# A two-layer hybrid trunk on one core: query rows and GpSimd products moved into the DeltaNet levels, unused products on TensorE, and the router with a stationary matrix

### What does this kernel compute?

```python
def _gated_delta_rule(q, k, v, g, beta, s0):
    ...
    decay = jnp.where(causal, jnp.exp(jnp.where(causal, diff, 0.0)), 0.0)
    kb = k * beta[..., None]
    A = jnp.where(strict, jnp.einsum('bnihk,bnjhk->bnhij', kb, k) * decay, 0.0)
    tmat = lax.linalg.triangular_solve(eye + A, eye, left_side=True, lower=True, unit_diagonal=True)
    ...
    qk = jnp.einsum('bnihk,bnjhk->bnhij', q, k) * decay
    ...
        v_new = u_c - jnp.einsum('bihk,bhkv->bihv', w_c, s)
        o = (jnp.einsum('bihk,bhkv->bihv', q_c * jnp.exp(gc_c)[..., None], s)
             + jnp.einsum('bhij,bjhv->bihv', qk_c, v_new))

def _moe(h, router_w, router_b, w_gate, w_up, w_down):
    s = jax.nn.sigmoid(jnp.einsum('btd,de->bte', h.astype(F32), router_w.astype(F32)))
    ...
```

### What does the change do?

In the head only the key rows are made (L725 keeps half its products), and only N is masked and exponentiated. The query rows follow after level 1 (x = 0) and level 2 (x = 1) into `bk[2]`; DVE adds their terms and ACT takes their exponentials a level later. POOL starts its four products per direction only when both first inverses U stand, and takes QK and the queries from the later exponential. The second product of a level moves from `bk[2]` to the upper half of `bk[1]`. `keep_busy` multiplies a 128x128 identity by 512 columns of the constants into a bank that nobody reads, eight times per step. The router keeps two 16-column pieces of `rw` stationary (32 columns in a quarter of the array, four quarters in turn), streams the 384 tokens past them, copies the result to SBUF and sums and turns it with three small products against a new constant, `fold16`.

```diff
+            def keep_busy(out, n):
+                for _ in range(n):
+                    mm(out, ident, cst[:, 0:512], start=True, stop=True)
...
-                        for n, row in enumerate((rowA, rowQ)):
-                            for h in range(H):
-                                last = mm(bk[n][:, h * P:(h + 1) * P],
-                                          pick_row(4 * x + h),
-                                          row[:, c * P:(c + 1) * P], start=True, stop=True)
+                        for h in range(H):
+                            last = mm(bk[0][:, h * P:(h + 1) * P], pick_row(4 * x + h), rowA[:, c * P:(c + 1) * P],
+                                      start=True, stop=True)
                         last.then_inc(bc_done, 1)
                     for a in range(4):
                         modulate_unit(STEP0[stp] + a, bank[6 + a // 2][:, a % 2 * 256:a % 2 * 256 + 256], range(KD))
+                    keep_busy(bank[5][:], 2)
                     for x, c, q, bk in both:
+                        if x:
+                            keep_busy(bank[5][:], 1)
                         pe.wait_ge(n_done, g * 6 + (q0 + x + 1))
...
+                    keep_busy(bank[1][:], 1)
+                    keep_busy(bank[4][:], 1)
                     for lv in range(LEVELS):
...
-                                last = mm(bk[2][:, h * 64:(h + 1) * 64], q["Tm"][:, h, :], q["Ys"][:, h, :],
+                                last = mm(bk[1][:, 256 + h * 64:320 + h * 64], q["Tm"][:, h, :], q["Ys"][:, h, :],
...
+                        if 1 <= lv < 3:
+                            x, c, q, bk = both[lv - 1]
+                            for h in range(H):
+                                last = mm(bk[2][:, h * P:(h + 1) * P], pick_row(4 * x + h), rowQ[:, c * P:(c + 1) * P],
+                                          start=True, stop=True)
+                            last.then_inc(bc_done, 1)
...
                             last.then_inc(ds_done, 1)
+                    keep_busy(bank[7][:], 3)
...
-                for t in range(NT):
-                    for k in range(KD):
-                        last = mm(bank[7][:, t * E:(t + 1) * E], hT[:, k, t * P:(t + 1) * P], rw[:, k, :],
-                                  start=(k == 0), stop=(k == KD - 1))
+                for k in range(KD):
+                    j, pair = 32 * (k % 4), rw[:, k - k % 2:k - k % 2 + 2, :].rearrange("p a e -> p (a e)")
+                    last = mm(bank[6][j:j + 32, 0:T], pair, hT[:, k, :], start=(k < 4), stop=(k >= 4))
...
+                        if t == 0 and half == 1:
+                            pe.wait_ge(logits_read, layer + 1)
+                            for u in range(NT):
+                                rows = mm(bank[7][:, u * E:(u + 1) * E], logits[:, u * P:(u + 1) * P], cc("fold16"),
+                                          start=True, stop=True)
...
-                        A(q["N"], q["N"], ACT.Exp)
-                        A(q["QK"], q["QK"], ACT.Exp)
-                        A(q["qe"].rearrange("p a b -> p (a b)"), bk[1][:], ACT.Exp).then_inc(exp_done, 1)
+                        act.wait_ge(arg_done, g * 12 + (2 * q0 + x + 1))
+                        A(q["N"], q["N"], ACT.Exp).then_inc(exp_done, 1)
...
+                        if 2 <= lv < 4:
+                            x = lv - 2
+                            q, bk = quad[x], bank[3 * x:3 * x + 3]
+                            act.wait_ge(arg_done, g * 12 + (2 * q0 + 2 + x + 1))
+                            A(q["QK"], q["QK"], ACT.Exp)
+                            A(q["qe"].rearrange("p a b -> p (a b)"), bk[2][:], ACT.Exp).then_inc(exp_done, 1)
...
+                act.wait_ge(router_done, 4 * layer + 1)
+                A(logits, bank[6][:, 0:T], ACT.Copy).then_inc(logits_read, 1)
...
+                        pool.wait_ge(u_done, g * 42 + (q0 * 7 + 2))
                         TT(q["kdec"], kTok[:, c], bc3(ecols[:, 3, c, 4 * x:4 * x + 4], P), ALU.mult)
...
+                        if 2 <= lv < 4:
+                            x, c, q, bk = both[lv - 2]
+                            dve.wait_ge(bc_done, g * 12 + (2 * q0 + 2 + x + 1))
+                            for h in range(H):
+                                last = STT(q["QK"][:, h, :], bk[2][:, h * P:(h + 1) * P],
+                                           cols[:, 0, c, 4 * x + h:4 * x + h + 1],
+                                           cc("neg_incl", x * P, x * P + P), ALU.add, ALU.add)
+                            last.then_inc(arg_done, 1)
```

More of the change, by code:

```diff
@@ L65 @@
 _C = [("ident", 128), ("ones", 1), ("neg_strict", 256), ("neg_incl", 256), ("pair", 256),
-      ("lev", 768), ("fold", 2), ("ehead", 32), ("sgn", 1), ("bwd", 1), ("eps", 1), ("neg1", 1), ("i16", 16),
+      ("lev", 768), ("fold", 2), ("fold16", 16), ("ehead", 32), ("sgn", 1), ("bwd", 1), ("eps", 1), ("neg1", 1), ("i16", 16),
       ("i4", 4), ("first", 16), ("place", 16)]
@@ L104, in constants @@
     put("fold", (j % 32 == np.arange(2)[None, :]).astype(np.float32))
+    put("fold16", (j % 32 == np.arange(16)[None, :] + 16 * (j // 32 % 2)).astype(np.float32))
     eh = np.zeros((P, H, 8))
@@ L293, in build @@
         upper, places = tk(P), tk(CAP)
+        logits = tk(T)
         own = tk.at[0]
@@ L411, in build @@
         router_sig = sem("router_sig")
+        logits_read = sem("logits_read")
         gate_done = sem("gate_done")
@@ L838, in experts @@
                                       hT[:, 4 * half + j, t * P:(t + 1) * P], ident)
+                        if t == 0 and half == 1:
[3 more added lines that the diff above has]
+                                          start=True, stop=True)
+                            rows.then_inc(router_done, 1)
                 last.then_inc(router_done, 1)
@@ L1327, in experts @@
             def experts(layer):
-                act.wait_ge(router_done, 3 * layer + 1)
+                act.wait_ge(router_done, 4 * layer + 1)
+                A(logits, bank[6][:, 0:T], ACT.Copy).then_inc(logits_read, 1)
+                act.wait_ge(router_done, 4 * layer + 2)
                 A(rt_s.rearrange("p a b -> p (a b)"), bank[7][:, 0:NT * E], ACT.Sigmoid).then_inc(router_sig, 1)
-                act.wait_ge(router_done, 3 * layer + 2)
+                act.wait_ge(router_done, 4 * layer + 3)
                 for t in range(NT):
@@ L1785, in _ @@
                     for x, c, q, bk in both:
-                        dve.wait_ge(bc_done, g * 6 + (q0 + x + 1))
+                        dve.wait_ge(bc_done, g * 12 + (2 * q0 + x + 1))
                         for h in range(H):
                             nc_ = cols[:, 0, c, 4 * x + h:4 * x + h + 1]
[L1789 to L1792, removed]
+                            last = STT(q["N"][:, h, :], bk[0][:, h * P:(h + 1) * P], nc_,
+                                       cc("neg_strict", x * P, x * P + P), ALU.add, ALU.add)
                         last.then_inc(arg_done, 1)
                     for x, c, q, bk in both:
-                        dve.wait_ge(exp_done, g * 6 + (q0 + x + 1))
+                        dve.wait_ge(exp_done, g * 12 + (2 * q0 + x + 1))
                         TT(q["N"], q["N"], Gs[:, c], ALU.mult).then_inc(n_done, 1)
@@ L1916, in route @@
                 L(TT(gates_, rt_a, bc3(rt_k, E), ALU.mult))
-                dve.wait_ge(router_done, 3 * layer + 3)
+                dve.wait_ge(router_done, 4 * layer + 4)
                 L(TT(rank[:, :, 0:E], bank[7][:, 64:64 + NT * E].rearrange("p (t e) -> p t e", t=NT), rt_m, ALU.mult))
```

5 lines of the change are left out of this document (2 added, 3 removed).

### Where does the old version spend its time?

How to read it: one execution, slowest core, us unless ns; L and a number is a source line. 1 busy time by engine, 2 the same in 40 slices (tenths; PEclk the granted TensorE clock), 3 DMA queues, 4 the chain that set the end, 5 groups by cost and what they waited for, 6 DMA issues and landing times.

```text
span 2020.4 us, 21014 instructions
## 1 busy us (share of the span) xinstructions
PE 1737.1 (86%) x7860; PEld 1099.6 (54%) x7860; DVE 569.1 (28%) x1293; ACT 454.8 (23%) x833; POOL 159.6 (8%) x188
## 2 busy tenths in 40 slices
PE   5799998897999989879599999669888877999984
PEld 3455677794556879755454333247666555433333
DVE  1564324523744343310400000045233232000002
ACT  2154412211544211110111111124333111111111
POOL 0010012200101021100000000102222001000001
PEclk8899867978998866789699999978999878999997
DMA  8122124131212244310559999640030254799982
GB/s 356 42 85 82 64 104 158 52 126 54 94 63 77 91 187 136 125 42 21 245 221 366 403 407 406 240 163 6 6 135 10 115 229 161 314 403 404 398 332 100
DMA packets 65335, 354.79 MB, mean 176 GB/s; under 512 B 7952, under 2 KB 8208, under 8 KB 28240
## 3 DMA queue, kind: packets, MB, share of 16 engines
q1 hardware_dynamic: 47888, 316.69, 39.8%
q10 hardware_dynamic: 13888, 24.13, 3.5%
q0 software_dynamic: 3456, 12.58, 1.7%
HBM read 331.87 MB, written 27.27 MB: 178 GB/s over the span
## 4 chain that ended last, share of the span: by engine, by line
PE 70%; DVE 11%; DMA 8%; ACT 5%; issue 4%; SPq 1%; ACTq 0%; DVEq 0%; POOL 0%; POOLq 0%
PE bank L660 10%; PE bank L881 7%; PE bank L899 4%; PE bank L761 4%; PE bank L932 4%; PE bank L820 4%; PE bank L745 4%; DMA work<-ws 4%; DMA ring<-ws 3%; PE bank L1086 3%; PE bank L944 2%; PE bank L1152 2%; PE bank L769 2%; PE bank L593 2%; PE bank L608 2%
## 5 line engine op out<-in xcount | busy, mean ns | idle before, releaser
L660 PE MATMUL bank<-hT,ring 128*128 128x384 f32 x768 | 265.9, 505 | 15.1 <-issue 10.4
L660 PEld LDWEIGHTS bank<-hT,ring 128*128 128x128 f32 x768 | 149.6, 198 | 122.9 <-issue 23.5
L1086 PE MATMUL bank<-hT,ring 128*128 128x384 f32 x256 | 92.7, 527 | 15.1 <-ACT work L1486 13.5
L881 PE MATMUL bank<-ring,work 128*128 128x512 f32 x192 | 90.5, 625 | 10.6 <-DMA ring<-ws 10.5
L1992 DVE TENSOR_TENSOR work<-bank,work 128x512 f32<-128x512 f32 x12 | 8.3, 694 | 305.7 <-PE bank L881 305.7
L761 PEld LDWEIGHTS bank<-work 128*128 128x128 f32 x576 | 88.2, 242 | 10.6 <-issue 10.6
L761 PE MATMUL bank<-work 128*128 128x64 f32 x576 | 92.9, 329 | 0.0
L820 PE MATMUL bank<-mix,ring 128*128 128x384 f32 x256 | 85.1, 496 | 8.7 <-DVE mix L1862 8.7
L881 PE MATMUL bank<-work 128*128 128x512 f32 x192 | 87.0, 605 | 6.3 <-DMA work<-ws 6.2
L587 PE MATMUL bank<-ring,small 128*32 128x256 f32 x768 | 75.2, 531 | 20.0 <-DMA ring<-ws 20.0
L1313 ACT ACTIVATE work<-bank 128x512 f32<-128x512 f32 x72 | 42.1, 597 | 218.8 <-PE bank L769 180.5
(11 more groups left out here) (349 smaller groups left out, 2565.0 us busy)
## 6 DMA issues: line engine op xcount, KB each, us to landing
ring<-ws SPq DMA_DIRECT2D x192, 1024.0 KB, 9.0
work<-ws SPq DMA_DIRECT2D x96, 1024.0 KB, 14.0
y_slots<-work ACTq DMA_DIRECT2D x24, 256.0 KB, 7.0
x_slots<-s_gla SPq DMA_DIRECT2D x22, 256.0 KB, 6.6
work<-x_slots ACTq DMA_DIRECT2D x40, 128.0 KB, 6.8
y_slots<-work ACTq DMA_DIRECT2D x40, 128.0 KB, 7.5
work<-x_slots ACTq DMA_DIRECT2D x16, 256.0 KB, 7.7
work<-lruw_in ACTq DMA_DIRECT2D x8, 256.0 KB, 2.9
```

The source lines that it names most:

```text
L660: last = mm(bank[b % 2][:, 0:T], w[:, b % 2, k, :], hT[:, k, :], start=(k == 0), stop=(k == KD - 1))
L881: last = mm(bank[2 + kind][:], xg[p % 2][:, k, :], w[:, k % 4, :], start=(k == 0), stop=(k == KD - 1))
L1086: last = mm(bank[2 * i + m][:, 0:T], w[:, m, k, :], hT[:, k, :], start=(k == 0), stop=(k == KD - 1))
```

### What were the times without the change?

| | |
|---|---|
| median of 3 runs (lowest to highest) | 2019.43 us (2017.17 to 2020.03) |
| the profiled execution | 2022.41 us |
| its span in the profile | 2020.4 us, 21014 instructions |
| mean granted TensorE clock | 0.874 of full speed |
| PE busy, DVE, ACT, POOL | 86%, 28%, 23%, 8% |
| chain that ended last | PE 70%, DVE 11%, DMA 8%, ACT 5% |

### What did the forecast say?

PE's own work and clock were taken to bound the levels. From 2022.4 us: head -13, clock -55, query rows +12, router -8 make 1958; less 3 for the median, 1955 us, range 1925 to 1998.

### Faster or slower?

New time over old: 0.965, so faster.

| | before | changed |
|---|---|---|
| median of the runs (lowest to highest) | 2018.3 us (2009.88 to 2020.03) | 1945.44 us (1942.86 to 1950.06) |
| ratio to before, 95% interval | | 0.965 (0.9615 to 0.9684) |
| span of the profiled execution | 2020.4 us | 1941.8 us |
| mean granted TensorE clock | 0.874 | 0.918 |
| six steps: heads, levels, tails, sum | 114.7, 263.1, 61.9, 439.8 us | 81.8, 224.9, 68.6, 375.3 us |

A second set of runs, on another chip, gave 0.9632 (0.9591 to 0.9672). Heads are counted from the first key row to level 0, levels from there to the first product with U and the state, tails on to the next step's key rows or the output sums: differences of starts in PE's timeline, summed over the six steps. So 64.5 of the 78.6 us lie in the DeltaNet steps. Heads gave 32.9, levels 38.2, and the tails took 6.7 back.

The account below looks back on a forecast made before the run.

Parts of the forecast that it names:

- The bound: In the six DeltaNet steps' levels, PE is busy 258 of 263 us; only its own work or clock can shorten them.
- The head, 2.1 us per step: From L725 to level 0, PE's need falls from 18.95 to 16.9 us, 13 us gained in all.
- modulation 5.08: Term in the head's sum: PE's modulation work there takes 5.08 us, counted as all at 2.4 GHz.
- The clock, 55 of 72 us: In the six steps' levels, 72 us are lost at 1.2 GHz, of which 55 come back.
- The query rows, 12 us: Moved into the levels, eight products per step add 1.95 us to PE's path, 12 us for six steps.
- The rival that they pull the clock down: Query rows after levels 1 and 2 drop the clock; levels 3 to 6 lose 17 to 19 us a step; 2058 us, chance 0.06.
- A fall behind the query rows: Sign of being wrong: the clock falls in a step's levels behind the query rows.
- the sign of being right: Levels of all six steps at 33 to 35 us plus 2 for query rows, granted clock above 0.93.
- The unused products: In head and step end: the price that replaces DVE's wait, 7.1 us of PE per step.
- POOL at nothing: Eight POOL products per step move into the levels; no cost taken, bound 18 us; only the tail might wait.
- The router, 8 us: Sixteen instructions 3.1, transposes 1.8, six small ones 1.3: together 6.2 us, a gain of 4.1 per layer, 8 in all.
- The page on transposes: Transposes count differently as PE-busy; this leans to the rival that the clock holds in half the steps, 1996 us, chance 0.14.

Follow-up runs that it names:

- The one-line run: The kernel before with one added wait: POOL starts its products only when both first inverses stand; 1932.6 us, ratio 0.959.
- The version with POOL's line and the router: The kernel before with POOL's later start (one line) and the new router, query rows in the head, no unused products; 1917.22 us, ratio 0.9478.
- the two runs that differ by them alone: Both the kernel before with POOL's later start and the new router: with unused products 1946.03 us, without them 1917.22 us.

### Why was the prediction right, and where its reasons were not?

The time came out within its range, 10 us under the forecast of 1955. By terms:

- **The bound.** Right: PE with its clock set the levels, and the two waits for DVE in the head preceded the fall. Two reasons were named for the wait, the masks for QK and POOL beside DVE's multiplications. The one-line run shows POOL to be the cause: 1.5 us each became 0.69, and both waits went, with all masks still in place.
- **The head, 2.1 us per step.** Mis-sized. With three products (2.67) ahead and 12.54 from the key rows on, a head takes 15.2 against 18.95, 3.7 less. The term that failed was "modulation 5.08", taken over from a stretch whose clock had just fallen behind 3.9 us of 8-row products. With half of these and dense products ahead the clock stayed, and it took 3.6. Heads and tails together gave 26 us where 13 were forecast, and that is more than the 10 us by which the forecast missed.
- **The clock, 55 of 72 us.** The 72 was too high. The version with POOL's line and the router, which has the old levels at 2.4 GHz, takes 197.7 us for all, so 263.1 - 197.7 = 65 was lost before. The estimate took half of all time at 1.2 GHz as lost, where a level with modulation goes from 10.84 to 5.82 us, a loss of 46%; that makes 67 of the 72. In the trace with the router alone the same levels lost 52. What came back is 51, the levels' 38 and 13 of query rows. I left 3 us per step, 18 in all; it was 13 in the two last steps together and 0.4 in each of the others.
- **The query rows, 12 us.** 1.08 from start to start for four products (the L785 rows above), 2.16 per step, 13 in all. The rival that they pull the clock down was right as a mechanism, in two of six steps instead of the four to five where it would have decided. A fall behind the query rows was named as a sign of being wrong, and it came; the windows of the other four steps, 36.0 to 36.1 us at 1.00, came out as the sign of being right.
- **The unused products.** Here the reasoning failed. I took them for the price that keeps the clock. They are a price: 30 us in the steps of the two runs that differ by them alone. They pay where a wait remains, as in the kernel before (ratio 0.9798). With the query rows in the head and POOL out of the way, PE has no long wait to fill, and the clock holds without them. In the changed kernel they win 16 us in the levels for 24 in heads and tails. That the sum came out although this reason failed is partly luck: their gain and their cost are only 8 us apart.
- **POOL at nothing.** Right: no tail waited for it, in any version.
- **The router, 8 us.** 5.0 and 5.8, 10.8 in all. In the first layer the sixteen instructions took 2.72 from start to start instead of 3.1, the six small ones 0.80 instead of 1.3.
- Steps and routers make 75.3 of 78.6 us. The other 3 lie elsewhere and their cause is open: the second profile of the changed kernel has the same steps and a span 5 us longer.
- **The page on transposes.** By the prediction's reading, its rule would have led nearer to 1996. In the version with POOL's line, L593's thin 1.8 us have eight transposes before and eight behind them, and the clock held; the version without unused products has the same neighbours, 0.83 us more of waiting, and fell. That doesn't show what transposes count for, and no run here separates them from products.

### What carries over to other kernels?

Before work is added to cover a wait, look at what stretches it: here two engines that ran beside each other made most of it, and one wait that kept them apart gave as much as the whole change. Price a stretch of TensorE at the clock that it will run at, not at the one of the old trace, and treat a stretch of 8-row products as a place where the clock may fall although PE is busy. Test each part of a composite change alone: of the four parts here two brought the gain, one did nothing beside them and one cost as much as it brought or more.

### What was not expected of the hardware?

DVE and POOL, both working from SBUF to SBUF, alternated: while both had work, each DVE multiplication took 1.3 to 1.75 us and each POOL product 1.5 to 1.7, against 0.69 and 1.04 to 1.27 alone. In the head of the earlier trace rows their ends come in turn, POOL at 719.26, DVE at 719.80, POOL at 720.71, DVE at 721.26:

```profile
717.72 1.54 POOL L1525 TENSOR_TENSOR work<-work 128x512 f32<-128x512 f32 x1
719.22 1.49 POOL L1521 TENSOR_TENSOR work<-work 128x512 f32<-128x512 f32 x1
...
718.34 1.46 DVE L1798 TENSOR_TENSOR work<-work,cst 128x512 f32<-128x512 f32 x1
719.84 1.42 DVE L1800 TENSOR_TENSOR work<-cst,work 128x512 f32<-128x512 f32 x1
```

The Trainium skill's page "SBUF — State Buffer", section "Who interferes with whom", says that a VectorE instruction with two SBUF inputs contends with a GpSimd instruction that reads SBUF, that one with at most one SBUF input does not outside some faster modes, and that the port pair shared by the two engines is an exclusive lock. The turns in this trace agree with it, and so do DVE's masks and subtractions with one input in PSUM: they kept their 0.42 us beside POOL in the one-line version's levels.

The clock went from 1.00 to 0.50 behind 8-row products although PE was busy all the time: behind 3.9 us of them in the earlier trace rows, and behind 1.1 us of them and almost 3 us of 64-column products in the changed kernel. It did so at the same place in both groups and in a second profile. The same instructions don't bring it down in every run. The query rows of level 1 did so in the second steps of the run with more unused products, which began 2.4 to 2.7 us earlier, and not in the changed kernel; and in the first group of the run with the router alone, 3 us earlier and with unchanged code, the falls lie elsewhere than in the trace of before. What decides between the places is open.
